# Hybrid recurrent and sparse-attention layer on eight cores: the end of the recurrence reordered around the top-k mask

### Which function is being tuned?

```
h = layer_norm(concat([meta, x], axis=1), ln_in_g, ln_in_b)
proj = h @ w_in      # x_lru, g_lru, q, c_kv, q_idx, k_idx, w_idx, gate_a, gate_b
# A: recurrence, 1280 channels in 10 blocks of 128
xc = causal_depthwise_conv(x_lru, conv_w, conv_b)          # width 4
r, i = sigmoid(xc @ w_rg_a + b_rg_a), sigmoid(xc @ w_rg_x + b_rg_x)
a = exp(-8 * r * softplus(-lam));  u = sqrt(1 - a*a) * (i * xc)
h_t = a_t * h_(t-1) + u_t
y_a = (h_t * gelu(g_lru)) @ w_branch_a
# B: score = sum over 8 heads of w_idx * relu(q_idx . k_idx), causal; 256 best keys of each query
s = (q absorbed by w_uk) . c_kv over those keys;  p = softmax(s)
y_b = ((p @ c_kv) expanded by w_uv) @ w_branch_b
mixed = sigmoid(gate_a) * y_a + sigmoid(gate_b) * y_b
x = layer_norm(alpha * h + mixed @ w_out)
x = layer_norm(alpha * x + square(relu(x @ w_up + b_up)) @ w_down + b_down)
```

### What does the change do?

- The last step of the loop is now step 9; the drain is written out. In it the threshold's last nine steps (`BITS` no longer gives step 9 any) and the three mask functions come behind the fold of block 8 and ahead of the drive, scan and copy of blocks 8 and 9. Those are new jobs of the list, kind `late`, inside attention rounds 0 and 1, with block 9's fold among them.
- `a_dec` and `th` have two buffers each, the second pair in the third of the early weight slots; the square of the decay goes into `r_gate` in place of `hid`. ScalarE waits for `selected` two blocks back. The convolution of block 9 lies in a region of its own.
- The list begins with the turns of `q`, then `ga`, `absorb` and `c` in turns, the first unit of `gb`, and only then score 0; TensorE has the four gates of the drain between them. The first eleven rounds use PSUM banks 0 and 1. The `g` rounds come behind the weighing of round 0, in round s = 2 of the list's loop. As one `gb` unit is ahead of the first score, the last round has no unit beside it.
- Third early slot: weights of the tail use it only once `selected` has reached 10, first for unit 3 of `ba`.

```diff
-TAIL_SLOTS = [(len(EARLY_UNITS) + s) % E_SLOTS for s in range(E_SLOTS)] + [H_FIRST + s for s in range(H_SLOTS)]
+TAIL_SLOTS = [0, 1] + [H_FIRST + s for s in range(H_SLOTS)]
+TAIL_CYCLE = TAIL_SLOTS[:4] + [E_SLOTS - 1] + TAIL_SLOTS[4:]
...
-    jobs = acc("ga0") + acc("ga1") + [("turn", "q", m) for m in range(2)]
-    jobs += [("turn", "c", m) for m in range(5)]
-    jobs += [("turn", "absorb", m) for m in range(4)] + [("turn", "g", m) for m in range(3)]
+    ga0, ga1 = acc("ga0"), acc("ga1")
+    jobs = [("turn", "q", m) for m in range(2)] + ga0[:1]
+    jobs += ga0[1:] + [("turn", "absorb", m) for m in range(2)] + ga1[:1]
+    jobs += [("turn", "absorb", m) for m in range(2, 4)] + ga1[1:] + [("turn", "c", m) for m in range(5)]
     fill = acc("gb0") + acc("gb1") + acc("ba")
+    jobs += [fill.pop(0), ("late", "drive", NB - 2)]
     for s in range(NT + 3):
         jobs += [("score", s, 0)] if s < NT else []
+        jobs += [("late", "state", NB - 2)] if s == 0 else []
         jobs += [fill.pop(0)] if fill else []
         if 1 <= s <= NT:
             jobs += [("turn", "prob", (s - 1, n)) for n in range(len(prob_rounds(s - 1)))]
+        if s == 1:
+            jobs += [("late", "state", NB - 1)]
         if 2 <= s <= NT + 1:
             jobs += [("weigh", s - 2, 0)]
+        if s == 2:
+            jobs += [("turn", "g", m) for m in range(3)]
...
-STEPS = NB + 3
...
-EARLY_JOBS = {NB: (0,), NB + 1: (1, 2), NB + 2: (3,)}
+EARLY_ROUNDS = 11
 KEY_BITS = 31
-BITS = [(0, 0), (3, 0), (4, 0)] + [(3 - n % 2, 0) for n in range(NB - 3)] + [(0, 2), (2, 1), (1, 0)]
+BITS = [0, 3, 4] + [3 - n % 2 for n in range(NB - 4)] + [0]
...
     def ps_turn(m):
-        return ps[:, 3 + m % 2, :]
+        return ps[:, (0 if m < EARLY_ROUNDS else 3) + m % 2, :]
...
+            if SLOT[u] == E_SLOTS - 1 and u >= FIRST_TAIL:
+                eng.wait_ge(selected, NB)
...
+        def decay(g):
+            act.wait_ge(r_done, g + 1)
...
+            if g >= 2:
+                act.wait_ge(selected, g - 1)
+            half = rate[:, g:g + 1]
+            act.activation(a_dec[g % 2], r_gate, ACT.Exp, scale=half, bias=half)
+            act.activation(th[g % 2], r_gate, ACT.Tanh, scale=half, bias=half)
+            act.drain()
+            act.activation(r_gate, a_dec[g % 2], ACT.Square).then_inc(decayed, 1)
...
+        input_copy(NB - 1)
+        input_gate(NB - 3)
+        root(NB - 3)
+        decay(NB - 2)
+        input_gate(NB - 2)
+        tail_job(0)
+        tail_job(1)
+        root(NB - 2)
+        decay(NB - 1)
+        for n in range(2, len(JOBS)):
...
+        convolve(NB - 1)
+        drive(NB - 3)
+        state(NB - 3)
+        fold(NB - 2)
+        for _ in range(KEY_BITS - sum(BITS)):
+            select_bit()
+        mask_above()
+        mask_ties()
+        mask_write()
         for n in range(len(JOBS)):
             tail_job(n)
...
+        input_gate(NB - 3)
+        for n in range(0, 2):
+            tail_job(n)
+        recurrence_gate(NB - 2)
+        tail_job(2)
+        input_gate(NB - 2)
+        tail_job(3)
+        recurrence_gate(NB - 1)
+        for n in range(4, 6):
+            tail_job(n)
+        input_gate(NB - 1)
```

More of the change, by code:

```diff
@@ L792, in tail_job @@
                 act.activation(o_row, ps_weigh, ACT.Copy, scale=inv[:, k:k + 1]).then_inc(o_ready, 1)
+            elif kind == "late" and name == "state":
+                if i == NB - 2:
+                    input_gate(NB - 1)
+                else:
+                    root(NB - 1)
             if kind == "acc" and i == ACC_UNITS[name][2] - 1 and name in ("wo", "dn"):
@@ new lines, in input_gate, with root @@
+        def input_gate(g):
+            act.wait_ge(i_done, g + 1)
+            if g >= 1:
+                act.wait_ge(driven, g)
+            act.activation(thirds(i_gate), ps_gate, ACT.Tanh, bias=column("b_x", g), scale=0.5).then_inc(i_ready, 1)
+        def root(g):
+            act.wait_ge(folded, g + 1)
+            act.activation(th[g % 2], th[g % 2], ACT.Sqrt, scale=-0.25).then_inc(root_ready, 1)
+        def decay(g):
+            act.wait_ge(r_done, g + 1)
+            if g == 0:
+                act.wait_ge(rate_ready, 1)
+            act.drain()
+            act.activation(thirds(r_gate), ps_gate, ACT.Tanh, bias=column("b_a", g), scale=0.5).then_inc(r_ready, 1)
+            act.drain()
+            if g >= 2:
[3 more added lines that the diff above has]
+            act.activation(th[g % 2], r_gate, ACT.Tanh, scale=half, bias=half)
+            act.drain()
+            act.activation(r_gate, a_dec[g % 2], ACT.Square).then_inc(decayed, 1)
@@ L827, in _ @@
+        for b in range(NB):
+            if b >= 1:
+                input_copy(b - 1)
+            if b >= 3:
+                input_gate(b - 3)
+                root(b - 3)
             if b + 2 < NB:
                 split_high(act, UNIT_OF["lru", b + 2])
-            if 0 <= gr < NB:
-                act.wait_ge(r_done, gr + 1)
-                if gr == 0:
-                    act.wait_ge(rate_ready, 1)
-                act.drain()
-                act.activation(thirds(r_gate), ps_gate, ACT.Tanh, bias=column("b_a", gr), scale=0.5).then_inc(r_ready, 1)
-                act.drain()
-                if gr >= 1:
-                    act.wait_ge(selected, gr)
-                half = rate[:, gr:gr + 1]
-                act.activation(a_dec, r_gate, ACT.Exp, scale=half, bias=half)
-                act.activation(th, r_gate, ACT.Tanh, scale=half, bias=half)
-                act.drain()
-                act.activation(hid, a_dec, ACT.Square).then_inc(decayed, 1)
+            if b >= 2:
+                decay(b - 2)
@@ L1143, in tail_job @@
                 dve.reciprocal(inv[:, k:k + 1], total[:, k:k + 1]).then_inc(inv_ready, 1)
+            elif kind == "late":
+                if name == "drive" or i == NB - 1:
+                    drive(i)
+                if name == "state":
+                    state(i)
+                    if i < NB - 1:
+                        fold(i + 1)
         def decay_rate():
```

178 lines of the change are left out of this document (90 added, 88 removed).

### Where does the old version spend its time?

One profiled execution on the slowest core, in us unless ns is written; L12 is line 12 of the kernel. 1 busy time (PEld: TensorE's weight loads), 2 busy tenths in 40 slices (PEclk: granted clock), 3 DMA queues, 4 the chain that ended last, 5 costly groups with the idle time before them and its releaser, 6 DMA issues.

```text
span 575.9 us, 6301 instructions; the slowest of 8 cores (571.2 to 575.9 us)
## 1 busy us (share of the span) xinstructions
PE 490.1 (85%) x2309; PEld 388.1 (67%) x2309; DVE 391.4 (68%) x528; ACT 327.8 (57%) x419; POOL 10.1 (2%) x15
## 2 busy tenths in 40 slices
PE   0578999987999899898948699999886489999993
PEld 0456777877898788787824365777674367777882
DVE  0884583345799999999978972433256847887885
ACT  3844643355466777776766634454253348886660
POOL 1100000100000000000000010000000000000000
PEclk9979999989999899999997899999997869999997
DMA  7985332111001111350097408432239929999920
GB/s 182 336 286 182 116 141 113 48 70 46 31 17 46 47 46 47 54 230 1 0 294 287 149 11 284 146 113 108 74 105 298 323 75 298 326 337 303 338 80 36
DMA packets 14494, 86.70 MB, mean 151 GB/s; under 512 B 1852, under 2 KB 2108, under 8 KB 6016
## 3 DMA queue, kind: packets, MB, share of 16 engines
q1 hardware_dynamic: 13280, 82.98, 44.3%
q10 hardware_dynamic: 864, 2.62, 1.4%
q0 software_dynamic: 320, 0.71, 0.4%
HBM read 85.78 MB, written 0.52 MB: 150 GB/s over the span
## 4 chain that ended last, share of the span: by engine, by line
PE 34%; DVE 27%; DVEq 8%; ACT 3%; issue 3%; ACTq 0%
PE ps L1212 22%; DVE conv L1036 5%; DVE junk L988 5%; DVE hid L1049 4%; PE ps L1522 4%; PE ps L1512 3%; DVEq L990 2%; PE ps L1437 2%; DVE th L1192 2%; DVE th L1047 2%; PE ps L1384 2%; DVEq L1035 2%; DVEq L1045 2%; DVE x_low L462 1%; DVE sel_less L991 1%
## 5 line engine op out<-in xcount | busy, mean ns | idle before, releaser
L491 DVE TENSOR_TENSOR tail_low<-land,tail_high 128x2048 fp32r<-128x2048 f32 x45 | 102.9, 2293 | 51.1 <-ACT tail_high L487 51.1
L1303 PE MATMUL ps<-hT,x_high 128*128 128x348 f32 x480 | 95.3, 335 | 12.6 <-ACT x_pad L812 12.5
L487 ACT ACTIVATE tail_high<-land 128x2048 fp32r<-128x2048 f32 x45 | 86.1, 1913 | 28.3 <-PE ps L1212 28.1
L1303 PEld LDWEIGHTS ps<-hT,x_high 128*128 128x128 f32 x480 | 81.3, 194 | 18.2 <-issue 16.5
L1303 PE MATMUL ps<-hT,x_low 128*128 128x348 f32 x240 | 52.5, 328 | 0.0
L1349 PE MATMUL ps<-conv,land 128*128 128x348 f32 x120 | 40.3, 474 | 9.5 <-ACT i_gate L823 9.5
L1212 PE MATMUL ps<-tail_high,x1T 128*128 128x512 f32 x128 | 44.3, 418 | 0.0
L1036 DVE SCALAR_TENSOR_TENSOR conv<-x_pad,par,conv 128x1044 f32<-128x1044 f32 x30 | 39.1, 1304 | 4.5 <-ACT conv L816 2.5
L1303 PEld LDWEIGHTS ps<-hT,x_low 128*128 128x128 f32 x240 | 42.0, 195 | 0.0
L988 DVE TENSOR_SCALAR_CACHE_REDUCE junk<-scores,sel_cand 128x1040 bf16<-128x1040 f32 x31 | 40.1, 1294 | 1.8
L1212 PE MATMUL ps<-tail_high,ffT 128*128 128x512 f32 x128 | 40.6, 397 | 0.0
(11 more groups left out here) (226 smaller groups left out, 849.6 us busy)
## 6 DMA issues: line engine op xcount, KB each, us to landing
land<-in_weights SPq DMA_DIRECT2D x66, 1024.0 KB, 8.2
land<-in_weights SPq DMA_DIRECT2D x8, 640.0 KB, 3.8
xin<-in_x SPq DMA_DIRECT2D x8, 512.0 KB, 11.4
land<-in_weights SPq DMA_DIRECT2D x2, 656.0 KB, 19.5
land<-in_weights SPq DMA_DIRECT2D x2, 512.0 KB, 5.2
cbias<-in_key_pos POOLq DMA_DIRECT2D x1, 520.0 KB, 4.1
xin<-in_x_own SPq DMA_DIRECT2D x1, 512.0 KB, 9.2
gain<-in_ln_in_g ACTq DMA_DIRECT2D x1, 512.0 KB, 9.4
```

Of the source, the lines that this page charges most:

```text
L487: act.activation(tail_parts(u)[0], raw(u), ACT.Copy).then_inc(tail_high, 1)
L491: dve.tensor_tensor(tail_parts(u)[1], raw(u), f32(tail_parts(u)[0]), ALU.subtract).then_inc(tail_lowered, 1)
L1303: last = pe.matmul(ps[:, q, 0:THIRD], w[wa], hT[xb][:, c, THIRD * q:THIRD * q + THIRD], start=c == 0 and n_pass == 0, stop=c == KC - 1 and ...
```

### What were the times without the change?

| | us |
|---|---|
| median of 3 runs (lowest, highest) | 590.65 (590.49, 591.42) |
| the profiled execution, its own time | 577.66 |
| its span on the slowest core, core 1 | 575.9 |
| spans of the other cores | 571.2 to 575.0 |
| busy: TensorE, VectorE, ScalarE | 490.1 (85%), 391.4 (68%), 327.8 (57%) |

### What was predicted before the run?

It took VectorE's recurrence chain to bound the kernel up to the mask, then a chain through three engines until about round 3. Gains of 3.1 and 2.3, 5.4 us in sum, gave 585.2 us, range 581.5 to 589.5.

### Faster or slower?

Faster: a run takes 0.59% less time than it did.

| | before | after |
|---|---|---|
| median, us (lowest to highest, runs) | 590.42 (577.33 to 603.06, 10) | 584.6 (574.42 to 592.85, 10) |
| ratio after to before, its 95% interval | | 0.9941 [0.9912, 0.9969] |
| forecast | | 585.2 (581.5 to 589.5), ratio 0.9908 |

The change makes the kernel faster by 0.6%. The ratio is of the few executions in which no die was held at a lower clock, two of after (574.5 in the mean) and three of before (577.9), 3.4 us apart, while the medians are of all. The forecast of 5.4 us lies just outside the ratio's interval, on the side of too much gain; the difference of the medians, 5.8, says less. In the profiled execution after the change two cores, 0 and 1, were granted a mean TensorE clock of 0.91 where the other six had 0.95 to 0.96, and took longer in attention; so I read core 4, and name others where they differ.

A forecast was written before the change was run, and what follows sets the result against it.

The forecast's parts named there:

- Mask written at 323.1, 14.6 earlier: End of the recurrence: VectorE, freed of late blocks and nearly all idle time, finishes the mask 14.6 us earlier, at 323.1.
- so fold 7 is ready at 282.7: no wait: Step 9: TensorE's half starts 3.5 us earlier, so fold 7's input is ready before VectorE wants it at 282.98.
- Work ahead of the mask done by 319.7: TensorE's last gate, three units, absorb and c rounds end at 319.7, hidden by 3.4 us before the mask.
- slower rival: Ahead of the mask: TensorE's work runs late at half clock, score 0 starts 14.9 us late, 600.2; chance 0.08.
- From the mask to score 4: Attention's first rounds: late blocks and clock spend 11.5 of 14.6 us; round 4's score begins at 359.0, 3.1 earlier.
- The last round gives 2.3: Last attention round: losing its unit saves 2.84 us, of which 0.55 turn into a wait for evictions, leaving 2.3.
- Later stages keep pace: Behind attention's last round: later stages keep their order and pace, with no gain or loss.
- The table load by its row: ScalarE in attention: a table load costs 1.28 us as its row reads, without the skill's further drain of 1.38.
- half of it on the chain: Attention's two table switches: with the skill's drain they cost 2.8 us more, half on the chain, making the sum 4.0.
- nothing runs ahead: Recurrence: only the a_dec wait goes, fold 7 still waits, mask at 327.1; gain 1.4 us, 589.2; chance 0.17.
- the clock holds: Attention's start: neither idle stretch lowers TensorE's clock; gain 5.7 + 2.3 = 8.0 us, 582.6; chance 0.22.
- 3.1 + 2.3: The forecast gain: 3.1 us at round 4's score plus 2.3 in the last attention round, 5.4 in sum.

The follow-up runs named there:

- e1: The change with both buffers kept, but ScalarE waiting for the copy to hsel one block back, as before; ratio to the kernel before 1.0026.
- e2: The change with drive, scan and copy of blocks 8 and 9 and the last fold back ahead of the mask; ratio to before 0.9995.
- e6: The change with block 9's square root replaced by a copy, dropping two table loads in attention; no ratio, maximum 1 to 2 takes 10.53 or 10.54 us.
- e5: The change plus unread matmuls on TensorE, 10 ahead of score 0 and 9 ahead of the g rounds; ratio to before 0.9897.
- e3: The change without the gb unit ahead of score 0, so the last round has a unit again; ratio to before 0.9931.
- e4: The change with block 9's jobs directly behind round 1's score, gb unit still ahead of score 0; no ratio, rest of span 426.1 to 427.3 us.
- e7: The change without the gb unit ahead of score 0 and with block 9's jobs directly behind round 1's score; ratio to before 0.9839.
- e10: The change with the last unit back, block 9 first, g rounds one round later, 14 unread matmuls ahead of score 0; no ratio, rest of span averages 422.8 us.

### Why was the prediction right, and where it was off?

The direction, the order of size and the mechanism held: the mask is earlier because ScalarE runs ahead and the late blocks are behind it (e1, e2), and most of that is paid back in attention. That the median of all executions, 584.6, is only 0.6 from the forecast is luck; the ratio has 3.4 us where 5.4 were forecast. Step by step, on core 4 (its recurrence began 2.51 us before that of core 1 of the earlier trace rows, so I add that):

- **Mask written at 323.1, 14.6 earlier.** Measured 325.25, 12.4 earlier, on cores 2, 4 and 5; 14.0 on cores 3, 6 and 7. The step that failed is "so fold 7 is ready at 282.7: no wait". The 3.5 us by which TensorE's half of step 9 was moved came out, but I priced it at full clock, and the wait of 2.0 for `x_low` that this opened was followed by half clock on this core: 1.31 of idle time. Cores 3 and 6 had the same wait and no fall; no run takes the wait away. The rest is 0.2 before the convolution and 0.6 of VectorE's own times; the 0.2 before fold 8 were in the forecast.
- **Work ahead of the mask done by 319.7.** Measured 317.61 + 2.51 = 320.1, which is also what the terms of the prediction add up to (301.4 + 1.9 + 10.8 + 6): its 319.7 is a slip. Two errors cancel in it: the last gate began at 303.0 instead of 301.4, and what stands behind it took 17.1 instead of 18.7. The cover was 5.4 us, as the mask itself was later. The slower rival never came near.
- **From the mask to score 4.** Forecast from the start of the writing: maximum 1 after 9.7, maximum 2 after 20.4, `hs` done after 30.8, score 4 after 37.1. Measured 9.2, 19.7, 30.1 and 35.5. Each operation and both falls of the clock were there; the chain was 1.6 shorter, half of it behind `hs`. Score 4 thus came 2.55 earlier than before instead of 3.1: two errors that nearly cancel. Over the six cores maximum 4 comes 1.9 to 5.2 earlier, 3.5 in the mean, by their position of the mask and their clock.
- **The last round gives 2.3.** From the last maximum to the turns of `o` before had 25.1; the change has 23.4 on four cores and 25.1 on two, so 1.7 or nothing, 1.1 in the mean. This is the term that was most mis-sized. What I missed: without the unit, TensorE waits 1.27 us for the evictions, not 0.55, and on cores 4 and 5 the clock then falls to half over the weighing, which takes back the rest. Cores 4 and 7:
```profile
397.59 0.77 PE L1494 MATMUL ps<-ident,prob 128*128 128x128 f32 x5 [1.27 <-ACT lat L787]
398.29 5.60 PE L1580 MATMUL ps<-ctok,pT 16*128 16x256 f32 x16
```
```profile
398.13 0.77 PE L1494 MATMUL ps<-ident,prob 128*128 128x128 f32 x5 [1.27 <-ACT lat L787]
398.83 3.91 PE L1580 MATMUL ps<-ctok,pT 16*128 16x256 f32 x16
```
- **Later stages keep pace.** From the last turns of `o` to the end: 157.0 in the mean of cores 2 to 7 against 156.7 of all before. Held, within 0.3.
- **The table load by its row.** Borne out by the row: the next operation follows at once. e6 shows that the load as it is costs the chain nothing. A load longer by 1.38 would have ended the root 1.27 behind `i_gate`, so "half of it on the chain" was reckoned well for a drain that is not there.

Of the rivals, "nothing runs ahead" is nearest to e1, which gained nothing where I gave that case 1.4; "the clock holds" is e5, in its first half. The sum: where 3.1 + 2.3 was forecast, the six cores have 3.5 at maximum 4, 4.7 at the last turns and, with 0.3 lost behind, 4.3 at the end. Core 4 has 2.55 + 0 = 2.6. By the ratio it is about 3.4, with 1.8 to 5.1 in the interval; why it is less than the trace's 4.3, if it is, stays open. The metric takes the slowest of cores that begin their recurrence up to 8 us apart.

### What carries over to other kernels?

When work is moved from ahead of a gate to behind it, count what each moved piece stands in front of there: of 12.4 to 14.0 us gained at the mask, 7 to 10 came back in attention, as operations between the maxima and as half clock. Some 3 of these hung on where block 9 stands in round 1, behind a weight split on VectorE and behind evictions on ScalarE; the two ended within 0.11 us of each other, so that taking one away alone gave nothing (e3) and moving block 9 alone gave 0.75 (e4), both together 3.0 (e7). A unit that serves as cover may be worth more than its own time: the last round, which lost its unit here, waited 1.27 us instead and ran at half clock on two cores. Price a matmul behind a new wait at both clocks, and look at every core, since the same program took from 1.22 to 2.07 us for the same six matmuls.

### What did the runs show of the hardware that I had not expected?

- The same idle stretch costs different cores different amounts. In the change cores 4, 6 and 7 all had 5.4 us without TensorE work ahead of score 0; the unit behind it took 5.46, 4.42 and 5.88 us. On core 6 the clock had fallen in the stretch from 318 to 320 (0.69) and was back in the one from 322 to 324 (0.96), some 3 us after score 0 began at 319.39; on core 4 it was at 0.52 still from 326 to 328, 3 to 5 us behind score 0 at 323.04.
- A wait of 1.27 us was followed by half clock on two cores (4 and 5) and by none on four. Length alone does not decide: in the same loop core 4 waited 2.39 us for `x_low` (to 233.76) and its six matmuls behind it took 1.22, at full clock; at 266.36 it had waited 2.02 and they took 2.03.
- The unread matmuls, 6.2 us of them on most cores, ended 2.8 us before score 0 (e10), and the clock held on seven cores. On core 7 it fell at about 318.7, some 2.2 us behind the last of them, and the unit behind score 0 took 4.43 us there. With 1.08 us left idle (e5) it held on all eight.
